# The first loads of an encoder block, grouped in larger pieces

## The diff under test

The loads of x become four, of two tiles (512 KB) each; before, tiles 0 and 1 came in one load each. The weights of contraction tile 0 come in one load of 384 KB for all three chunks; before, those of the first chunk (128 KB) and of the other two (256 KB) were two loads. The order of issue is x 0-1, weights 0, weights 1, then for each further pair of tiles weights and x. ScalarE still makes the high parts in the same pieces and the same order, each after the load that now holds it. The layout of the weights in HBM follows the edges.

```diff
-FIRST_EDGES = [0, COLS, FIRST_COLS, 2 * FIRST_COLS, 4 * FIRST_COLS, 6 * FIRST_COLS, 8 * FIRST_COLS]
+FIRST_EDGES = [0, FIRST_COLS, 2 * FIRST_COLS, 4 * FIRST_COLS, 6 * FIRST_COLS, 8 * FIRST_COLS]
...
-        x_loaded = [sem(f"x_loaded{i}") for i in range(5)]
+        x_loaded = [sem(f"x_loaded{i}") for i in range(4)]
...
             def load_x(i):
-                d = slice(i, i + 1) if i < 2 else slice(2 * i - 2, 2 * i)
+                d = slice(2 * i, 2 * i + 2)
                 sp.dma_start(h[:, d, :], xT[:, d, :]).then_inc(x_loaded[i], 16)
 
             load_x(0)
             load_first(0)
             load_first(1)
-            load_x(1)
-            load_first(2)
             for q in range(1, 4):
-                load_first(q + 2)
-                load_x(q + 1)
+                load_first(q + 1)
+                load_x(q)
...
             def x_ready(d):
-                return x_loaded[d if d < 2 else d // 2 + 1], 16
+                return x_loaded[d // 2], 16
 
             high(0, G_FFN1, x_ready(0))
             first_high_of(0, 0, COLS)
-            first_high_of(1, COLS, FIRST_COLS)
+            first_high_of(0, COLS, FIRST_COLS)
             high(1, G_FFN1, x_ready(1))
-            first_high_of(2, FIRST_COLS, 2 * FIRST_COLS)
+            first_high_of(1, FIRST_COLS, 2 * FIRST_COLS)
             for q in range(1, 4):
                 for k in (2 * q, 2 * q + 1):
-                    first_high_of(q + 2, k * FIRST_COLS, (k + 1) * FIRST_COLS)
+                    first_high_of(q + 1, k * FIRST_COLS, (k + 1) * FIRST_COLS)
                     high(k, G_FFN1, x_ready(k))
```

## The program it belongs to

```python
D_MODEL = 1024; SEQ = 512; D_FF = 2816

def swiglu(x, w_gate, w_up, w_down):
    return (jax.nn.silu(x @ w_gate) * (x @ w_up)) @ w_down

def reference(x, mem, g_ffn1, w1_gate, w1_up, w1_down, ...):
    h = x
    for l in range(DEPTH):
        h = h + 0.5 * swiglu(rmsnorm(h, g_ffn1[l]), w1_gate[l], w1_up[l], w1_down[l])
        ...   # mixer, cross attention, second feed-forward
    return rmsnorm(h, g_final)
```

## Where the time went without the edit

| what | before |
|---|---|
| time, median of 3 runs | 571.31 us (570.21 to 571.35) |
| profiled execution | 570.91 us, span of its slowest core (core 4) 569.1 us |
| spans of the 8 cores | 565.7 to 569.1 us |
| TensorE busy | 557.6 us, 98% |
| VectorE, ScalarE busy | 41%, 30% |
| chain that ended last | TensorE 94%, DMA 2% |

### Its profile

The page is one execution under the profiler, slowest core; times in us unless marked ns, Lnnn a source line. Parts: engine busy times, 40 slices in busy tenths (PEclk is TensorE's granted clock), DMA queues, the critical chain, the costliest instruction groups (busy, mean ns, idle before and its releaser), DMA issues.

```text
span 569.1 us, 7182 instructions; the slowest of 8 cores (565.7 to 569.1 us)
## 1 busy us (share of the span) xinstructions
PE 557.6 (98%) x3101; PEld 436.6 (77%) x3101; DVE 235.4 (41%) x283; ACT 171.1 (30%) x218; POOL 19.6 (3%) x29
## 2 busy tenths in 40 slices
PE   8899999999999999999999999999999999899996
PEld 7688888888888888888888888876975667765664
DVE  3847642632442542533243437668752232221101
ACT  3735422411122232411023023543673520320011
POOL 0000000000000000000000000010005310000000
PEclk9899999999999999999999999999999999999999
DMA  8967422422332332241154533439989999999992
GB/s 208 322 242 227 143 75 74 137 85 75 112 111 74 93 130 75 81 141 56 56 172 145 163 112 111 149 114 297 341 245 328 305 328 336 344 336 337 338 331 89
DMA packets 16878, 105.79 MB, mean 186 GB/s; under 512 B 2128, under 2 KB 2768, under 8 KB 5328
## 3 DMA queue, kind: packets, MB, share of 16 engines
q1 hardware_dynamic: 16128, 104.41, 56.8%
q10 hardware_dynamic: 720, 0.94, 0.6%
HBM read 105.08 MB, written 0.26 MB: 185 GB/s over the span
## 4 chain that ended last, share of the span: by engine, by line
PE 94%; DMA 2%; DVE 1%; ACT 1%; issue 1%; SPq 0%; DVEq 0%
PE ps_b L1368 17%; PE ps_a L387 7%; PE ps_a L388 7%; PE ps_a L389 7%; PE ps_b L387 6%; PE ps_b L388 6%; PE ps_b L389 6%; PE ps_d L387 4%; PE ps_d L388 4%; PE ps_d L389 4%; PE ps_c L387 4%; PE ps_c L388 4%; PE ps_c L389 4%; DMA h<-xT 2%; PE ps_d L1391 1%; PE ps_a L1490 1%
## 5 line engine op out<-in xcount | busy, mean ns | idle before, releaser
L534 ACT ACTIVATE w_hi<-raw 128x2048 fp32r<-128x2048 f32 (+1 forms) x33 | 61.1, 1856 | 73.8 <-PE ps_c L389 35.8
L843 DVE TENSOR_TENSOR w_lo<-raw,w_hi 128x2048 fp32r<-128x2048 f32 (+1 forms) x33 | 73.2, 2218 | 1.5 <-ACT w_hi L534 1.5
L387 PE MATMUL ps_a<-x_parts,w_hi 128*128 128x512 f32 x160 | 62.6, 392 | 0.0
L389 PE MATMUL ps_a<-x_parts,w_lo 128*128 128x512 f32 x160 | 62.3, 389 | 0.0
L388 PE MATMUL ps_a<-x_parts,w_hi 128*128 128x512 f32 x160 | 62.3, 389 | 0.0
L387 PE MATMUL ps_b<-x_parts,w_hi 128*128 128x512 f32 x144 | 56.0, 389 | 0.0
L388 PE MATMUL ps_b<-x_parts,w_hi 128*128 128x512 f32 x144 | 56.0, 389 | 0.0
L389 PE MATMUL ps_b<-x_parts,w_lo 128*128 128x512 f32 x144 | 56.0, 389 | 0.0
L1368 PE MATMUL ps_b<-raw,scaled 128*64 128x256 f32 (+1 forms) x448 | 50.0, 375 | 0.0
L1368 PEld LDWEIGHTS ps_b<-raw,scaled 128*64 128x64 f32 x448 | 30.6, 137 | 15.1 <-issue 2.1
L843 DVE TENSOR_TENSOR up_t<-ps_b,row_factor 128x1024 f32<-128x1024 f32 x10 | 12.2, 1223 | 67.2 <-PE ps_b L389 67.2
(11 more groups left out here) (251 smaller groups left out, 837.9 us busy)
## 6 DMA issues: line engine op xcount, KB each, us to landing
raw<-stream SPq DMA_DIRECT2D x89, 1024.0 KB, 9.4
raw<-stream SPq DMA_DIRECT2D x4, 768.0 KB, 4.7
first_raw<-stream SPq DMA_DIRECT2D x3, 768.0 KB, 13.8
h<-xT SPq DMA_DIRECT2D x3, 512.0 KB, 14.0
mem<-memT SPq DMA_DIRECT2D x1, 1024.0 KB, 9.9
raw<-stream SPq DMA_DIRECT2D x2, 512.0 KB, 32.2
h<-xT SPq DMA_DIRECT2D x2, 256.0 KB, 4.7
first_raw<-stream SPq DMA_DIRECT2D x1, 384.0 KB, 6.3
```

Of the source, the lines that this page charges most:

```text
L387: nc.tensor.matmul(out, a[0], b[0], start=start, stop=False)
L389: return nc.tensor.matmul(out, a[1], b[0], start=False, stop=stop)
L534: return nc.scalar.activation(out, in_, ACT.Copy, scale=scale)
L843: return nc.vector.tensor_tensor(out, a, b, op)
```

## Forecast, written ahead of the run

TensorE, 98% busy, was taken to bound the kernel, with only its start open to change. 571.3 us plus 1.0 lost on core 5, less a small gain from fewer issues and a smoother start, gave 571.9 us, range 570.0 to 574.0.

## Measured

The kernel needs nearly the same time, 0.33% more.

The changed kernel takes 572.67 us (median of 20 runs), the kernel before 570.78 us (median of 20 runs beside them); the ratio is 1.0033, with a 95% interval of 1.0023 to 1.0043. It is slower by 0.33%, some 1.9 us.

The account below looks back on a forecast made before the run.

Parts of the forecast that it names:

- 1.0 us of loss: Core 5, start of TensorE: tile 0 ends at 14.4 us, where tile 1 was ready at 13.4, so 1.0 us is lost.
- only the start matters: TensorE, after the first eight contraction tiles have started: runs without a gap, so only its start, paced by loads, counts.
- the first product comes at about 8.0 us on core 4 and 10.3 on core 5: Start of TensorE: first product needs 896 KB instead of 384, landed at 7.62 and 9.94 us, plus a 0.40 copy.
- the third tile of x stays where it was: Loads at the start: still behind 2.5 MB, landing at about 15.9 us, perhaps 0.4 us earlier for two issues fewer.
- a shorter wait for the third tile: Core 4, first contraction: wait cut from 2.2 to about 1.2 us, may spare the clock's fall, some 1.5 us.
- the strongest way to slower: After the warm-up: idle grows from 0.45 to 4 us on a late core, clock falls at first products, 574 us.

Follow-up runs that it names:

- the first run: The changed kernel with 32 warm-up matmuls instead of 14: 570.99 us, ratio 1.0014 to the kernel before.

## Looking back

### Why the prediction was right in its range and short in its size

The main cause of the measured loss of 1.9 us (ratio 1.0033) is TensorE's clock. The larger loads put the first product off from 6.5 to 8.8 us (mean of the cores), TensorE idles 1 to 3.6 us behind its warm-up instead of at most 0.9, and on 4.3 of 8 cores per run the clock is then at 1.2 GHz for some 3 to 5 us of products; before, 0.6 to 1.0 cores per run fell, in the profiled execution after waits for the second or third tile of x. Shown by this: with 23 warm-up matmuls instead of 14, and the same late first product, the changed kernel took 569.63 us, ratio 0.9989 (0.9975 to 1.0003). A smaller part is the late start itself on the core that starts last: the slowest core of the profiled execution, with its first product at 10.05 us, took 570.6 us; at full clock it would have taken 568.0 (an estimate, 10.05 + 28.7 + 529.3, by the stretches in the first point below), and the slowest core of before, in executions where none fell, took 567.1 on average.

The prediction gave 571.9 us, in a range of 570.0 to 574.0, and this lies nearer the measured 572.67 than its reasoning deserves; that is in part luck. It put 0.42 on no change within 0.2% and 0.40 on slower, and slower it was; its 1.0 us of loss was booked for a late start on one core, while the loss came from the clock on several.

- That only the start matters, as TensorE runs without a gap behind it: right. The matmul that adds up the squares, ahead of the last of the eight tiles, comes a constant 28.7 us behind the first product on every core of the changed kernel that kept its clock, and from there to the end all cores of both kernels take 529.2 to 529.6 us.
- That the first product comes at about 8.0 us on core 4 and 10.3 on core 5: right on average, wrong by core. It was 8.83 and 8.88 us. The 2 us between the cores of before were not a property of the core; in the changed kernel the late one is core 7, 10.05 us. A landing time read from one core of one execution is a draw from a spread, and since the slowest core is the time, the spread is what counts.
- That the third tile of x stays where it was, perhaps 0.4 us earlier, and core 4 still waits about 1.2 us for it: the step was mis-sized. ScalarE started on it at 14.2 us on average instead of 14.9, on core 4 at 13.37 instead of 15.91, and no core waited for it. With the weights alone in one load it was as early (14.1 us), with x alone too (13.9). The Trainium skill, "DMA: Bandwidth & Descriptors", section "Bandwidth", advises to batch loads to 1 MiB and more. The regrouped loads here stay below that; for those behind the first the trace is in line with the advice (0.7 us earlier behind the same bytes, though with fewer issues too, which no run tells apart), and for the first it shows the price: the x load of 512 KB was complete 5.1 to 6.7 us after its issue, the one of 256 KB after 3.1 to 4.4.
- That 1.0 us is lost on core 5 because tile 0 would end later than tile 1 had been ready: this term failed. It was added to the 569.0 us that core 5 took before, and these held a fall of the clock already, after a wait for the split weights of tile 1, of which none is left in the changed kernel (core 5 before; products follow at 0.43 us instead of 0.23):

```profile
13.56 0.77 PE L387 MATMUL ps_a<-x_parts,first_high 128*128 128x512 f32 x1 [2.51 <-DVE first_low L843]
14.13 0.63 PE L388 MATMUL ps_a<-x_parts,first_high 128*128 128x512 f32 x1
```

A start at the forecast 10.3 us comes to 568.3 us at full clock (an estimate: 10.3 + 28.7 + 529.3), not 570.0. On average, a start that is 2.3 us later and waits that are gone nearly cancel: with nine more warm-up matmuls the cores that kept their clock took 566.9 us, those of before 566.3. But with no wait left a later start costs in full: with 32 warm-up matmuls in the kernel before, and a first product at 10.5 us, the cores took 568.4 us on average and the kernel 571.16 (ratio 1.0022).

- That a shorter wait for the third tile spares core 4 the clock's fall, with the fall behind the warm-up only as the strongest way to slower, at 574 us: this is the step that mis-sized the sum. The first half came true, core 4 went from 569.1 to 566.7 us. But the second was the rule and not the exception: five of the eight cores of the profiled execution. On the slowest the fall cost 2.6 us (31.3 us instead of 28.7 from first product to square sum), on the other four 1.4 to 1.6. The forecast left this loss out of its sum, and so came to +0.6 us of the 571.3 us it started from.
- That idle time itself, not the late start, takes the clock, as the prediction's way to slower had it: shown by a pair. With the loads of before and a first product at 10.4 us on average, after an idle wait, 7.5 of 8 cores per run fell and the kernel took 573.59 us (ratio 1.0058); at 10.5 us, after 32 warm-up matmuls, none fell and it took 571.16 us (1.0022).

### What to carry to other kernels

Where a warm-up bridges the time to the first load, its length and the first load's size are one setting: whoever makes the first load larger has to lengthen the warm-up by the same time, and no further. Here nine more warm-up matmuls ended about when the data came and took the loss away (569.63 us); eighteen more held the first product back by 1.7 us and gave 570.99. Group the loads that are far from use, and keep those that release the first work small: merging the first weights alone cost nothing here, merging the first two tiles of x is what moved the start most, and both together moved it furthest. In a time set by the slowest of eight cores, count in all runs how many cores meet the bad case, not what the slowest core of one trace did.

### What the runs showed of the hardware that was not expected

The same wait doesn't always end the same way. In the run with only x in a larger load core 4 idled 3.04 us behind its warm-up and went on at full clock:

```profile
1.00 4.72 PE L1308 MATMUL ps_d<-ones 128*128 128x128 f32 x28 [1.00 <-POOL ones L473]
8.76 0.47 PE L1274 MATMUL ps_a<-x_parts,first_high 128*128 128x512 f32 x1 [3.04 <-DVE x_parts L859]
9.07 0.40 PE L1275 MATMUL ps_a<-x_parts,first_high 128*128 128x512 f32 x1
```

while in the same execution core 3 fell after 1.80 us, and in the changed kernel cores 0, 3 and 5 after 1.9 to 2.0. With nine more warm-up matmuls core 3 waited 1.79 us and kept its clock. So a wait changes the odds, and no single execution gives them.

Warm-up matmuls don't have a steady pace: 14 of them (28 records) took from 4.7 to 6.3 us by core, at 7 records per us in the first microseconds and up to 12 later in the longest one, although the granted clock is shown as 1.00 throughout. Eighteen more added 3.9 us on core 0 of the changed kernel (9.57 us against 5.71), 0.21 us each; the estimate before the first run, that they would end at 8.3 to 9.0 us, was some 2 us short (10.2 to 11.2 us). The number has to be set by a trace.
